# Expert weights as twelve pieces of 16 KB runs through six places of 2 MB; the guest projection in half its room, with its results staged in DRAM

## The edit

A piece of expert weights becomes 2 MB: both rows of `w_mlp1` (or all four of `w_mlp2`) that a partition holds in DRAM one behind the other, a run of 16 KB. A round has 12 such pieces, six places of 2 MB hold them (two of them the ring of the other stages), and a seventh, the room of the hidden values, is used once in the first round. Weights are waited for and reloaded every two steps. The guest gets a room of its own with two raw slots and one buffer each for the high and the low part; its results pass through a buffer of 4 KB per partition to two DRAM tensors, which the second block's projection loads. The sigmoid's four quarters share two buffers, and three small tiles move into the room of the hidden values, so that in the first round the gate rows are made after the last up step. A guest turn is added in the second round. The diff, cut to its core:

```diff
-MOE_PLACES, MOE_EXTRA, MOE_FIRST, LEAD = 8, 6, 14, 6
+MOE_PLACES, MOE_PIECES = 6, 12
...
-GUEST_SLOTS = 4
+GUEST_SLOTS = 2
...
+        self.dram["kept_tok"] = nc.dram_tensor("kept_tok", (P, 2, TOKW), F32, kind="Internal").ap()
+        self.dram["kept_feat"] = nc.dram_tensor("kept_feat", (P, 5, S), F32, kind="Internal").ap()
...
-            if turn % TURNS in GUEST_TURNS:
+            if turn % TURNS in GUEST_TURNS or turn == TURNS + 10:
...
+            self.moe_more.append(self.sb("moe_ring", [P, 2, KC * CW], ctx=ctx))
+            self.guest_room = self.sb("guest_room", [P, 4, SPAN], ctx=ctx)
+            self.guest_out = self.sb("guest_out", [P, 2, SPAN], ctx=ctx)
...
-        spare = self.moe_more[2][:, :, :].rearrange("p a (b c) -> p (a b) c", c=SPAN)
-        raw = spare[:, 0:GUEST_SLOTS, :]
-        his, los = (self.over(f"guest_{part}", [P, 2, SPAN], self.moe_more[2], 4 * SPAN * (GUEST_SLOTS + 2 * b), F32R)
+        out = self.guest_out
+        raw = self.guest_room[:, 0:GUEST_SLOTS, :]
+        his, los = (self.over(f"guest_{part}", [P, SPAN], self.guest_room, 4 * SPAN * (GUEST_SLOTS + b), F32R)
...
+        nth = {x: m for m, x in enumerate(taken_at)}
+        before = {1: (0,), 2: (1,), 6: (2,), 7: (2, 3, 4, 5, 6), 8: (7,)}
+        room = lambda x: out[0:plan[x][4], plan[x][1] // 2 % 2, S * (plan[x][1] % 2):S * (plan[x][1] % 2) + S]
...
         def sync(sp):
-            for turn in range(n + 4):
-                if turn == 0:
-                    sp.wait_ge(halves_done.sem, LEAD + 3)
-                x = turn + turn % 2
-                if x < n and (turn == 0 or turn % 2 == 1):
-                    if x >= GUEST_SLOTS:
-                        sp.wait_ge(lo_ready.sem, lo_ready.at(x - GUEST_SLOTS + 2))
-                    at = x % GUEST_SLOTS
-                    sp.dma_start(raw[:, at:at + 2, :].rearrange("p a b -> p (a b)"),
-                                 self.dram["vecs"][:, first + SPAN * x:first + SPAN * (x + 2)])\
-                        .then_inc(landed[at // 2], 16)
+            for turn in range(n + 5):
+                x = turn - 4
+                if x in taken_at:
+                    kind, i, *_ = plan[x]
+                    sp.wait_ge(taken.sem, taken.at(taken_at[x]))
+                    if kind == "tok":
+                        src, dst = out[:, :, :], self.dram["kept_tok"][:, :, SPAN * i:SPAN * i + SPAN]
+                    else:
+                        src, dst = room(x), self.dram["kept_feat"][0:plan[x][4], i, :]
+                    sp.dma_start(dst, src).then_inc(self.guest_kept[nth[x]], 16)
+                if turn < n and turn % GUEST_SLOTS == 0:
+                    if turn:
+                        sp.wait_ge(lo_ready.sem, lo_ready.at(turn))
+                    sp.dma_start(raw.rearrange("p a b -> p (a b)"),
+                                 self.dram["vecs"][:, first + SPAN * turn:first + SPAN * (turn + GUEST_SLOTS)]).then_inc(landed[0], 16)
                 yield
...
-                x = turn - 1
-                if 0 <= x < n:
-                    act.wait_ge(landed[x % GUEST_SLOTS // 2], 16 * (x // GUEST_SLOTS + 1))
-                    if x >= 2:
-                        act.wait_ge(sums.sem, sums.at(x - 1))
-                    nc.scalar.copy(buffer(his[:, x % 2, :], x), buffer(raw[:, x % GUEST_SLOTS, :], x))\
-                        .then_inc(hi_ready.sem, hi_ready.one())
                 x = turn - 3
                 if 0 <= x < n and ends[x]:
                     kind, i, *_ = plan[x]
                     act.wait_ge(sums.sem, sums.at(x + 1))
+                    for m in before.get(nth[x], ()):
+                        act.wait_ge(self.guest_kept[m], 16)
                     for t, b in enumerate(outs(x)):
                         if kind == "tok":
-                            op = nc.scalar.copy(tok_c[:, t, SPAN * i:SPAN * i + SPAN], self.bank[b][:, :])
+                            op = nc.scalar.copy(out[:, t, :], self.bank[b][:, :])
                         else:
-                            op = nc.scalar.copy(feat[i], self.bank[b][0:plan[x][4], 0:S])
+                            op = nc.scalar.copy(room(x), self.bank[b][0:plan[x][4], 0:S])
                         op.then_inc(taken.sem, taken.one())
+                x = turn - 1
+                if 0 <= x < n:
+                    act.wait_ge(landed[0], 16 * (x // GUEST_SLOTS + 1))
+                    if x >= 1:
+                        act.wait_ge(sums.sem, sums.at(x))
+                    nc.scalar.copy(buffer(his, x), buffer(raw[:, x % GUEST_SLOTS, :], x))\
+                        .then_inc(hi_ready.sem, hi_ready.one())
                 yield
...
-                    nc.vector.tensor_tensor(buffer(los[:, x % 2, :], x), buffer(raw[:, x % GUEST_SLOTS, :], x),
-                                            buffer(his[:, x % 2, :], x).bitcast(F32), ALU.subtract)\
+                    nc.vector.tensor_tensor(buffer(los, x), buffer(raw[:, x % GUEST_SLOTS, :], x),
+                                            buffer(his, x).bitcast(F32), ALU.subtract)\
...
-        if isinstance(i, int) and i == 0 and j < MOE_FIRST:
-            return (0, 1, 2, 3, 8, 9, 10, 11, 4, 5, 6, 7, 12, 13)[j], 16
-        if isinstance(i, int) and i == 0:
-            return (0, 1, 2, 3, 10, 11, 4, 5, 6, 7)[j - MOE_FIRST], 32
-        return j % MOE_PLACES, i * 48 + 16 * (j // MOE_PLACES)
+        if isinstance(i, int) and i == 0 and j <= MOE_PLACES:
+            return j, 16
+        return (j + 5) % MOE_PLACES, i * 32 + 16 * ((j + 5) // MOE_PLACES)
+
+    def moe_next(self, g):
+
+        return g + MOE_PLACES + (g < MOE_PLACES) if g != MOE_PLACES else None
 
     def moe_place(self, x):
 
-        own, shared = MOE_PLACES // 2, MOE_PLACES
-        if x < own:
-            return self.moe_more[x // 2][:, x % 2, :]
-        if x < shared:
-            return self.ring[:, x - own, :, :].rearrange("p a b -> p (a b)")
-        if x < shared + 2:
-            return self.moe_more[2][:, x - shared, :]
-        return self.tokens[0][:, x - shared - 2, :] if x < shared + 4 else self.hidden_room[:, x - shared - 4, :]
+        if x in (4, 5):
+            own = self.ring[:, 2 * (5 - x):2 * (5 - x) + 2, :, :]
+            return own.rearrange("p a b c -> p (a b c)")
+        own = self.hidden_room if x == MOE_PLACES else self.moe_more[x]
+        return own[:, :, :].rearrange("p a b -> p (a b)")
 
     def moe_load(self, sp, j, expert, i):
 
         own, place = bass.ds(expert, 1), self.moe_spot(i, j)[0]
-        if j < 2 * KC:
-            w = self.dram["w_mlp1"][0].rearrange("e (c p r) n -> e c r p n", p=P, r=2)[own, j // 4, j // 2 % 2, :, :]
+        if j < KC:
+            w = self.dram["w_mlp1"][0].rearrange("e (c p r) n -> e c p (r n)", p=P, r=2)[own, j // 2, :, :]
         else:
-            w = self.dram["w_mlp2"][0].rearrange("e (c p r s) n -> e c r p (s n)", p=P, r=2, s=2)[own, (j - 16) // 4, j // 2 % 2, :, :]
+            w = self.dram["w_mlp2"][0].rearrange("e (c p r) n -> e c p (r n)", p=P, r=4)[own, (j - KC) // 2, :, :]
...
-            for j in range(MOE_FIRST - 2, MOE_FIRST):
-                self.moe_load(sp, j, j % 2, 0)
+            self.moe_load(sp, MOE_PLACES, 0, 0)
             self.load(sp, b2[:, :], self.dram["b_mlp2"][0])
             self.refill(sp, len(side["chunks"]))
-            for j in range(MOE_PLACES, MOE_PLACES + SLOTS):
-                counter, value = self.free_at[self.n_moe - SLOTS + j - MOE_PLACES]
-                sp.wait_ge(counter.sem, value)
+            for j in (5, 4):
+                for slot in range(2 * (5 - j), 2 * (5 - j) + 2):
+                    counter, value = self.free_at[self.n_moe - SLOTS + slot]
+                    sp.wait_ge(counter.sem, value)
...
-        glu, lin, sig = (self.over(f"moe_{n}", [P, 4, 256], self.hidden_room, 4096 * (b + 1)) for b, n in enumerate(("glu", "lin", "sig")))
+        glu, lin = (self.over(f"moe_{n}", [P, 4, 256], self.hidden_room, 4096 * (b + 1)) for b, n in enumerate(("glu", "lin")))
+        sig = self.over("moe_sig", [P, 2, 256], self.hidden_room, 4096 * 3)
+        back = self.over("moe_back", [PAIR, S], self.hidden_room, 4096 * 3 + 2048)
+        gated = self.over("moe_gated", [P, 2, PAIR], self.hidden_room, 4096 * 3 + 3072)
         y = self.moe_y
-        back = self.sb("moe_back", [PAIR, S], ctx=ctx)
         sel = self.sb("moe_sel", [P, 2, PAIR], ctx=ctx)
-        gated = self.sb("moe_gated", [P, 2, PAIR], ctx=ctx)
...
-                    step_landed(i, kk)
+                    if kk % 2 == 0:
+                        step_landed(i, kk // 2)
...
+                    if q >= 2:
+                        act.wait_ge(hidden.sem, i * 4 + (q - 1))
...
-                    dve.wait_ge(halves_done.sem, i * steps + (LEAD + 6))
+                    dve.wait_ge(halves_done.sem, i * steps + (ups if isinstance(i, int) and i == 0 else 6))
                     select_gated(i, tiles)
...
-                def load_step(i, step, experts_of):
-
```

(118 more changed lines are left out.)

49 lines of the change are left out of this document (19 added, 30 removed).

## The program it belongs to

```python
def moe_ffn(h, router_w, router_b, w_mlp1, b_mlp1, w_mlp2, b_mlp2):
    xt = h.reshape(b * s, d)                                  # 256 x 1024
    logits = (xt @ router_w + router_b).astype(jnp.float32)
    top_vals, top_idx = lax.top_k(logits, TOP_K)
    top_w = jax.nn.softmax(top_vals, axis=-1)
    combine = jnp.einsum('tk,tke->et', top_w, jax.nn.one_hot(top_idx, N_EXPERTS, dtype=jnp.float32))
    def expert_step(acc, params):
        w1, b1, w2, b2, gate_e = params                       # w1 1024 x 2048, w2 1024 x 1024
        u = xt @ w1 + b1
        glu = jnp.minimum(u[:, ::2], SWIGLU_LIMIT)
        lin = jnp.clip(u[:, 1::2], -SWIGLU_LIMIT, SWIGLU_LIMIT)
        a = glu * jax.nn.sigmoid(SWIGLU_ALPHA * glu) * (lin + 1)
        out = a @ w2 + b2
        return acc + gate_e[:, None] * out.astype(jnp.float32), None
    acc, _ = lax.scan(expert_step, acc0, (w_mlp1, b_mlp1, w_mlp2, b_mlp2, combine))

def token_mixers(u, uc, w_in, ...):                           # second block
    (na_q, na_k, ...) = jnp.split(u @ w_in, IN_SPLITS, axis=-1)
    (na_qc, na_kc, ...) = jnp.split(uc @ w_in, IN_SPLITS, axis=-1)   # uc: the context tokens
```

## Where the time went without the edit

| | |
|---|---|
| time, median of 3 | 2382.97 us (2380.52 to 2384.88) |
| the profiled execution's own time | 2382.32 us |
| its span | 2380.5 us |
| PE busy | 2248.7 us (94%) |
| DVE busy | 957.3 us (40%) |
| ACT busy | 660.2 us (28%) |
| DMA queue q1 | 617.60 MB, 68.6% of 16 engines' span |
| pieces of expert weights | 378 issues of 1024 KB, 11.3 us (moe_ring) and 13.4 us (ring) median to landing |

### Its profile

One profiled execution on the slowest core, in us unless ns is written; L12 is line 12 of the kernel. 1 busy time (PEld: TensorE's weight loads), 2 busy tenths in 40 slices (PEclk: granted clock), 3 DMA queues, 4 the chain that ended last, 5 costly groups with the idle time before them and its releaser, 6 DMA issues. The chain is left out here.

```text
span 2380.5 us, 32660 instructions
## 1 busy us (share of the span) xinstructions
PE 2248.7 (94%) x13332; PEld 1427.9 (60%) x13332; DVE 957.3 (40%) x1734; ACT 660.2 (28%) x1062; POOL 114.8 (5%) x136
## 2 busy tenths in 40 slices
PE   7999999999999999999989988999999999889998
PEld 4866444434344444444447554778888878458997
DVE  3355322221122222221236665654344454666664
ACT  3343211101111111111033544342222253454433
POOL 0100000000000000000000041200000110111001
PEclk9999999999999999999999998999999999999999
DMA  9577899999999999999995444232332324445652
GB/s 348 143 289 277 340 394 418 420 419 419 421 419 420 419 418 421 419 421 418 421 360 193 142 142 145 78 97 74 112 106 68 118 79 147 150 153 142 179 180 85
DMA packets 229492, 619.68 MB, mean 260 GB/s; under 512 B 12096, under 2 KB 156480, under 8 KB 170848
## 3 DMA queue, kind: packets, MB, share of 16 engines
q1 hardware_dynamic: 229344, 617.60, 68.6%
HBM read 614.41 MB, written 1.05 MB: 259 GB/s over the span
## 5 line engine op out<-in xcount | busy, mean ns | idle before, releaser
L2242 PE MATMUL banks<-ring,moe_x 128*64 128x512 f32 (+1 forms) x1248 | 222.5, 595 | 27.1 <-DMA ring<-in_w_mlp 26.9
L2879 PE MATMUL banks<-ff_xhi,ff_whi 128*128 128x512 f32 (+1 forms) x704 | 238.0, 338 | 7.9 <-DVE ff_xlo L2775 7.3
L2879 PE MATMUL banks<-ff_xlo,ff_whi 128*128 128x512 f32 (+1 forms) x704 | 236.9, 336 | 0.0
L2879 PE MATMUL banks<-ff_xhi,ff_wlo 128*128 128x512 f32 (+1 forms) x704 | 236.9, 336 | 0.0
L2242 PE MATMUL banks<-moe_ring,moe_x 128*64 128x512 f32 (+1 forms) x1280 | 227.7, 595 | 1.2 <-DMA moe_ring<-in_w_mlp 1.2
L577 DVE TENSOR_TENSOR ff_wlo<-ring,ff_whi 128x2048 fp32r<-128x2048 f32 (+2 forms) x72 | 152.1, 2112 | 97.2 <-ACT ff_whi L568 94.8
L2486 DVE SCALAR_TENSOR_TENSOR res<-banks,mod,res 128x256 f32<-128x256 f32 x136 | 59.5, 479 | 302.8 <-PE banks L2263 292.6
L2242 PEld LDWEIGHTS banks<-ring,moe_x 128*64 128x64 f32 (+1 forms) x1248 | 71.0, 126 | 169.0 <-issue 168.7
L568 ACT CAST ff_whi<-ring 128x2048 fp32r<-128x2048 f32 (+2 forms) x72 | 126.8, 1761 | 124.8 <-PE banks L2911 118.3
L2242 PEld LDWEIGHTS banks<-moe_ring,moe_x 128*64 128x64 f32 (+1 forms) x1280 | 69.2, 126 | 147.8 <-issue 147.0
L2879 PEld LDWEIGHTS banks<-ff_xhi,ff_whi 128*128 128x128 f32 x704 | 133.7, 190 | 25.3 <-DVE ff_xlo L2775 7.9
(11 more groups left out here) (483 smaller groups left out, 3752.3 us busy)
## 6 DMA issues: line engine op xcount, KB each, us to landing
moe_ring<-in_w_mlp SPq DMA_DIRECT2D x190, 1024.0 KB, 11.3
ring<-in_w_mlp SPq DMA_DIRECT2D x188, 1024.0 KB, 13.4
ring<-in_w_ada SPq DMA_DIRECT2D x64, 1024.0 KB, 5.0
ring<-in_w_ffn_in SPq DMA_DIRECT2D x88, 512.0 KB, 5.1
ring<-in_w_in SPq DMA_DIRECT2D x60, 512.0 KB, 5.0
ring<-in_w_out SPq DMA_DIRECT2D x24, 512.0 KB, 4.5
ring<-in_w_ffn_out SPq DMA_DIRECT2D x32, 384.0 KB, 3.2
moe_ring<-in_vecs SPq DMA_DIRECT2D x21, 512.0 KB, 15.5
```

What stands on the lines that cost most here:

```text
L2242: mm = nc.tensor.matmul(u_bank[o][c:c + n_cols, :], x[:, kk, c:c + n_cols], piece(i, 2 * kk + m)[:, 512 * o:512 * o + 512], start=False, s ...
L2879: mm = nc.tensor.matmul(bank[:, 0:width], w[:, k, :], xp[:, k, :], start=(k == 0 and term == 0), stop=(k == KC - 1 and term == 2))
```

## Forecast, written ahead of the run

The prediction took saturated transfers and a nearly always busy PE to bound the mixture together. About 31 us of added PE stalls, against 27 us of weight waits mostly vanishing, gave +7 us: 2390 us, range 2369 to 2412 us.

## Timing with the edit

Change in run time: +0.65%.

The kernel after takes 2399.03 us in the median (2396.35 to 2399.80), the kernel before 2382.35 us beside it: a ratio of 1.0065 with a 95% interval of 1.0053 to 1.0077, so about 16 us slower. The profiled execution has a span of 2396.9 us, 16.4 us more than before.

A forecast was written before the change was run, and what follows sets the result against it.

The forecast's parts named there:

- the mechanism named for it: In the guest's turn 7, gating waits for guest matmuls, high part and low part, so it begins 3 us later.
- the sum: Over the mixture, PE stands still about 31 us longer, its 27 us of waits mostly vanish: +7 us.
- Two things bound the mixture at once: In the mixture, transfers are saturated at 420 GB/s and PE is busy for 481 of 500 us.
- 2.1 us in each of 13 rounds: Gating starts 3 us later in a guest round, gathers hide about 1 us; charged 28 us in all.
- the late gate rows of the first round: In the first round the gate rows come late; charged 3 us of PE standing still.
- 27 us of waits for weights: PE's waits for weights in the whole kernel, all that better loading can give back; stalls make them mostly vanish.
- Longer runs give up to 2%: In weight loads, 16 KB runs pay any fixed cost half as often: 0 to 16 us of some 880 saturated us.
- more room lets the queue fill earlier: In the weight queue, four more megabytes of steady room let it fill a few us earlier.
- Staging costs about 6 us: Storing the guest's results adds 2.6 MB of transfers, about 6 us at 420 GB/s.

## Afterwards

### Why the forecast had the direction and not the size

The forecast was slower by 7 us, to 2390 us in a range of 2369 to 2412; the kernel became slower by 16 us, to 2399 us. The direction came out, and the mechanism named for it exists, but the largest single loss was not in the sum. Without that loss the kernel took 2385.6 us, only 0.1% over the kernel before. That the direction came out so clearly is therefore in part luck.

**The main cause of the measured outcome is a late issue of weights at the end of the written rounds.** SyncE waits there for steps behind which it has nothing to load, and so reaches the first loads of the following loop only after the fourth down step: nothing was issued from 1150 to 1173 us, the DMA share was 0.32 from 1160 to 1180 us, PE stood 11.7 us on one piece, and it began again at the lower clock (0.50 from 1180 to 1190 us). With these waits left out, and nothing else changed, the kernel fell from 2399.0 to 2385.6 us. With the same waits put into the kernel before, alone, that one rose from 2383.6 to 2393.9 us. This step was missing from the forecast: the forecast counts how much the new loop of SyncE keeps in flight, and has no term for where it waits with nothing left to issue. It is a step that the diff shows, as the wait moved out of the condition.

**Two things bound the mixture at once, the transfers and PE: right.** The transfers ran at a share of 1.00 to 1.01 through 330 to 1000 us in both kernels, and PE was busy for 96 to 97% of that stretch. The clearest sign is the exchange of one wait for another. The guest's high part now waits for its matmuls, the low part for the high part, and gating for both. The forecast put this at 2.1 us in each of 13 rounds, called 28 us (it is 27), plus 3 us for the late gate rows of the first round, and set it off against 27 us of waits for weights that would mostly vanish. Measured, PE's waits on hidden values and gathered tokens came to 23 us (16.7 and 6.0 and 0.5), the gating of one round began 2.9 us later where 3 were forecast, and the waits for weights fell to 15.5 us, of which 14.1 stand in the last round, with the late issue. So 1.4 us of such waits were left ahead of it, where the forecast's sum allows some 3 us.

When the low part was moved behind the gating, 17 to 18 us of waits disappeared and 5 to 6 us of time did (2399.0 to 2392.8 us, and 2385.6 to 2380.7 us without the late issue). The rounds of the profiled executions, timed alone, put the gain higher, at 9.0 and 8.2 us. By either measure only a quarter to a half of the stall came through.

**Longer runs give up to 2%: right.** The rate in the steady stretch was 420 GB/s for runs of 8 KB and 425 for 16 KB once the two losses above were mended; in the kernel after as it stands it was 422. Loading the same places in runs of 8 KB, with the late issue and the low part's place mended, cost 12.1 us (2380.7 to 2392.8 us), within the forecast's 0 to 16 us. The sum of the forecast leaves this gain out, as if it were hidden behind PE. It was not hidden: the transfers still bound the mixture. The thirteen rounds in the middle show both sides: they took 802.7 us before and after, so there the gain just paid for the guest's stall and the stores, and 796.6 us with the late issue and the low part's place mended. The other gain that the forecast named, that more room lets the queue fill earlier, did not come: from 250 to 330 us the DMA share was 0.80 in the kernel after and 0.87 before.

**Staging costs about 6 us: right, 7.2 us measured** when the nine stores and the waits for them were left out (2380.7 to 2373.5 us). This term, too, was named and then not put into the sum.

So the loss adds up, though the terms are not independent. By the medians it is: late issue +13, low part in front of the gating +5, staging +7, longer runs -12, together +13 of the 16 us. By the rounds of the profiled executions alone, which leave out how early the mixture begins (242 to 248 us from one execution to another), it is: late issue +12.5, low part +8.2, staging +6.8, longer runs -11.5, and the first interval between gathers +1.8, together +17.8 of the 18.4 us by which all rounds grew. The 1.8 us of the first interval fit the late gate rows, though no run changed those alone: the trace shows a wait of 1.7 us for the selection there, where the forecast had 3. The coarser steps, and the two raw slots of the guest, were not isolated.

The Trainium skill, "DMA: Bandwidth & Descriptors", section "Where 436 GB/s comes from", puts the ceiling of the 16 ports that a core's DMA engines share at 435.2 GB/s. The trace agrees with it as a bound: none of the 40 slices of any run here passed 428 GB/s. Stretches of 10 us read up to 436, but with a DMA share above 1.00, and so are too short to test it. The Trainium skill's page "DMA: Bandwidth & Descriptors", section "Why small descriptors are slow (HBM only)", gives a fixed cost of about 3 cycles per packet; by it, an estimate, going from 8 KB (256 beats of 32 B) to 16 KB would give 0.6%. The measured rates differ by 1.2%, and the packets' own times by 1.6%, so here the measurement decides.

### What to carry to other kernels

When a loop is written out in part and a rolled loop follows, look at what the issuing engine still waits for after its last useful issue: a wait that stands ahead of the question whether there is something to load delays the first loads behind it. Where the queue is saturated otherwise, this cost the lost transfer time one for one: 14 us of it and 13.5 us of time in the kernel after, 10 and 10.3 us when the waits were put into the kernel before. In a stretch where the transfers and TensorE are both near their limit, don't add up stalls: taking 17 us of one wait away gave 5 to 6 us of time (8 to 9 us of the rounds alone), and the rest came back as waits for weights and for gathered tokens. Bytes and rate do count there: 2.6 MB of stores cost 7 us, and a rate higher by 1.2% gave 12 us.

### What the runs showed of the hardware

Packets of 8192 bytes took 311 ns in the median in the trace of the kernel before, and packets of 16384 bytes took 612 ns in that after: 10 ns less than two of the shorter, which is 1.6%. It agrees with the rates of 421 and 427 GB/s in the best slices of the two kernels. A run of 16 KB went out as one packet throughout: from 450 to 1150 us, 17,398 of the 23,326 packets of the kernel after were of 16384 bytes, and of 8192 bytes there were 10.

In the kernel after the granted clock was 1.00 from 1150 to 1175 us. PE stood still from 1174.0 to 1185.8 us, and from 1180 to 1190 us the clock was 0.50, the lower of its two levels. A matmul behind the stall took 1.06 us, where the same one takes 0.59 us at the full clock:

```profile
1186.67 1.06 PE L2247 MATMUL banks<-ring,moe_x 128*64 128x512 f32 x1
```
